# The merged heads of each tile transposed by a DMA from SBUF to SBUF

**Trace summary.** The page is one execution under the profiler, slowest core; times in us unless marked ns, Lnnn a source line. Parts: engine busy times, 40 slices in busy tenths (PEclk is TensorE's granted clock), DMA queues, the critical chain, the costliest instruction groups (busy, mean ns, idle before and its releaser), DMA issues.

```text
span 1879.7 us, 34452 instructions; the slowest of 8 cores (1871.4 to 1879.7 us)
## 1 busy us (share of the span) xinstructions
PE 1713.5 (91%) x12538; PEld 848.1 (45%) x12538; DVE 926.5 (49%) x1673; ACT 793.7 (42%) x1364; POOL 61.1 (3%) x81
## 2 busy tenths in 40 slices
PE   5887898889888888887689999999999999999998
PEld 2443444444444444444334444444444444444444
DVE  1476688868767777766423232332323333233212
ACT  2567878868768888886621010110101101011010
POOL 0101000000000000000100000000000000000000
PEclk8998999999999999997799999999999999999999
DMA  9954333333235221139792301103021030210201
GB/s 274 293 167 116 87 116 116 116 105 94 71 70 116 71 72 60 49 82 174 131 193 51 124 12 68 67 1 123 12 79 57 3 121 12 79 56 17 74 1 67
DMA packets 62628, 169.11 MB, mean 90 GB/s; under 512 B 5632, under 2 KB 22656, under 8 KB 62464
## 3 DMA queue, kind: packets, MB, share of 16 engines
q1 hardware_dynamic: 43904, 144.04, 22.6%
q0 software_dynamic: 18560, 22.87, 8.8%
HBM read 156.21 MB, written 33.55 MB: 101 GB/s over the span
## 4 chain that ended last, share of the span: by engine, by line
PE 65%; DVE 12%; issue 9%; ACT 9%; DMA 4%; DVEq 1%; ACTq 0%; SPq 0%; POOLq 0%
PE p_po L950 16%; PE p_pss L932 16%; PE p_pss L927 16%; ACT t_P L1167 5%; PE p_fb L763 5%; PE p_fb L728 4%; PE p_po L875 3%; DMA t_stage<-w_mod 2%; PE p_pss L684 2%; DVE t_P L1275 1%; DVE t_T L1221 1%; PE p_pss L854 1%; PE p_pss L848 1%; DVE t_qk_bf L1242 1%; DVE t_raw L1228 1%
## 5 line engine op out<-in xcount | busy, mean ns | idle before, releaser
L1182 ACT ACTIVATE t_sg<-p_pss 128x512 f32<-128x512 f32 x176 | 105.1, 597 | 783.4 <-PE p_pss L927 765.8
L1167 ACT ACTIVATE t_P<-p_pss 128x1024 bf16<-128x1024 f32 x378 | 379.8, 1017 | 109.3 <-PE p_pss L848 55.3
L932 PE MATMUL p_pss<-t_xn2T,t_wu 128*128 128x512 bf16 x1408 | 334.3, 380 | 6.3 <-DVE t_actT L1533 6.3
L927 PE MATMUL p_pss<-t_xn2T,t_wg 128*128 128x512 bf16 x1408 | 333.2, 380 | 0.0
L1533 DVE TENSOR_TENSOR t_actT<-p_pss,t_sg 128x512 bf16<-128x512 f32 x176 | 121.7, 691 | 410.8 <-PE p_pss L932 404.2
L950 PE MATMUL p_po<-t_wd,t_actT 128*128 128x512 bf16 x1408 | 305.2, 379 | 0.0
L728 PE MATMUL p_fb<-t_w_in_bf,t_xnT 128*128 128x512 bf16 (+1 forms) x1168 | 268.1, 364 | 4.7 <-ACT t_raw L1013 1.3
L932 PEld LDWEIGHTS p_pss<-t_xn2T,t_wu 128*128 128x128 bf16 x1408 | 138.0, 98 | 173.6 <-issue 8.4
L950 PEld LDWEIGHTS p_po<-t_wd,t_actT 128*128 128x128 bf16 x1408 | 137.8, 98 | 166.1
L927 PEld LDWEIGHTS p_pss<-t_xn2T,t_wg 128*128 128x128 bf16 x1408 | 136.7, 98 | 159.5 <-issue 0.8
L1544 DVE TENSOR_TENSOR t_tmp<-p_po,t_g_bc 128x512 f32<-128x512 f32 x64 | 44.3, 692 | 212.5 <-PE p_po L950 212.5
(11 more groups left out here) (153 smaller groups left out, 1488.0 us busy)
## 6 DMA issues: line engine op xcount, KB each, us to landing
t_stage<-w_mod SPq DMA_DIRECT2D x24, 1024.0 KB, 8.9
t_xt<-x SPq DMA_DIRECT2D x32, 512.0 KB, 5.1
t_xres<-x SPq DMA_DIRECT2D x32, 512.0 KB, 4.3
xs_scratch<-t_xres SPq DMA_DIRECT2D x32, 512.0 KB, 3.1
t_xin<-xs_scratch SPq DMA_DIRECT2D x32, 512.0 KB, 5.1
t_xrs<-xs_scratch SPq DMA_DIRECT2D x32, 512.0 KB, 4.2
out<-t_xrs SPq DMA_DIRECT2D x32, 512.0 KB, 2.7
t_ebias<-biasB POOLq DMA_DIRECT2D x21, 256.0 KB, 7.7
```

Source lines behind the costliest of these rows:

```text
L927: mm = e.matmul(pg[J % 2], wg[g][:, k, jj * 128:(jj + 1) * 128], xn2T[blk % 2][:, k, :], start=(k == 0), stop=(k == 7))
L932: mm = e.matmul(pu[J % 2], wu[g][:, k, jj * 128:(jj + 1) * 128], xn2T[blk % 2][:, k, :], start=(k == 0), stop=(k == 7))
L1167: e.activation(P[:, G % RP, :], pss[G % 2][:], AF.Exp).then_inc(s_P, 1)
L1182: e.activation(sg[:], pg[J % 2], AF.Silu).then_inc(s_sg, 1)
```

**Old kernel.**

| what | us |
|---|---|
| time, median of 3 runs | 1881.05 (1880.3 to 1883.88) |
| the profiled execution: span of the slowest core | 1879.7 |
| spans of the 8 cores | 1871.4 to 1879.7 |
| PE busy, of the span | 1713.5 (91%) |
| DVE busy | 926.5 (49%) |
| ACT busy | 793.7 (42%) |
| within 300 to 700 us: PE, DVE, ACT busy of 400 | 349.54, 303.86, 313.93 |
| mean busy share of the DMA engines within 300 to 700 us | 0.31 |
| granted TensorE clock, mean of the cores | 0.973 to 0.976 |

**Computes.**

```
def _merge(o_a, o_b, g_a, g_b, w_out):
    return jnp.concatenate([_rms_norm(o_a, g_a), _rms_norm(o_b, g_b)], axis=-1) @ w_out

h = _modulate(_rms_norm(x, norm1_g), sh1, sc1)
...
o_a = _window_gqa_latent(q_a, k_a, v_a, k_ac, v_ac, sink_a)      # (SEQ, 512)
o_b = _neighbourhood_latent(q_b, k_b, v_b, k_bc, v_bc, rpb_b)    # (SEQ, 512)
x_new = x + g1 * _merge(o_a, o_b, on_a, on_b, w_out)
h2 = _modulate(_rms_norm(x_new, norm2_g), sh2, sc2)
x_new = x_new + g2 * _swiglu(h2, w_gate, w_up, w_down)
```

**Change tried.** SP issues one transposing DMA from `m_bf` to `mT` per tile, at the head of a turn's SP work. The eight TensorE transposes, their PSUM bank and the VectorE copy are gone; the projection waits for the DMA, and so does the next write of `m_bf`. TensorE's turn has one piece less, and the PSUM banks are dealt out anew without the "mT" uses.

```diff
             uses += [("chunk", x, 3)]
         if 0 <= x - 1 < NX and it <= LAG:
             uses += [("keys", x - 1)]
-        if 0 <= m < NT:
-            uses += [("mT", m)]
         if x < NX:
             uses += [("chunk", x, 4)]
         if 0 <= x - 1 < NX and it > LAG:
...
             uses += [("xnT", (it + 1) // 2, 1)]
         if 0 <= m < NT:
             uses += [("out", m, 1)]
-    uses += [("mT", NT - 1), ("out", NT - 1, 0), ("out", NT - 1, 1)]
+    uses += [("out", NT - 1, 0), ("out", NT - 1, 1)]
     uses += [("xn2T", t) for t in range(4, NT)]
     early = uses.index(("chunk", LAG, 0))
     return {u: i % 6 if i < early else i % 2 for i, u in enumerate(uses)}
...
         d_xt = [sem("d_xt0"), sem("d_xt1")]
         d_rope = [sem("d_rope0"), sem("d_rope1")]
         d_xres, d_xs = sem("d_xres"), sem("d_xs")
+        d_mT = sem("d_mT")
         d_wg = [sem("d_wg%d" % g) for g in range(NG)]
         d_wu = [sem("d_wu%d" % g) for g in range(NG)]
         d_wd = [sem("d_wd%d" % g) for g in range(NG)]
...
         d_out = [sem("d_out0"), sem("d_out1")]
 
         s_slab, s_col, s_T, s_C, s_QX, s_QY = sem("s_slab"), sem("s_col"), sem("s_T"), sem("s_C"), sem("s_QX"), sem("s_QY")
-        s_mTp, s_OP, s_S, s_PV = sem("s_mTp"), sem("s_OP"), sem("s_S"), sem("s_PV")
+        s_OP, s_S, s_PV = sem("s_OP"), sem("s_S"), sem("s_PV")
         s_tr2, s_pg, s_pu, s_pd = sem("s_tr2"), sem("s_pg"), sem("s_pu"), sem("s_pd")
 
         s_sil, s_esink, s_row, s_eC, s_P, s_eb = sem("s_sil"), sem("s_esink"), sem("s_row"), sem("s_eC"), sem("s_P"), sem("s_eb")
...
                                                                      sem("s_rope"), sem("s_raw"), sem("s_red"), sem("s_qk"), sem("s_acc"))
         s_eQX, s_eQY, s_mk, s_den, s_rcp, s_oA, s_oB = (sem("s_eQX"), sem("s_eQY"), sem("s_mk"), sem("s_den"), sem("s_rcp"),
                                                        sem("s_oA"), sem("s_oB"))
-        s_mA, s_mB, s_emT, s_x = sem("s_mA"), sem("s_mB"), sem("s_emT"), sem("s_x")
+        s_mA, s_mB, s_x = sem("s_mA"), sem("s_mB"), sem("s_x")
         s_xn2, s_xn2T, s_hid, s_y1, s_y = sem("s_xn2"), sem("s_xn2T"), sem("s_hid"), sem("s_y1"), sem("s_y")
 
         s_vone, s_rg = sem("s_vone"), sem("s_rg")
...
             def store_x(m):
                 sp.wait_ge(s_x, 2 * m + 2)
                 e.dma_start(out=xs_d[m * 128:(m + 1) * 128, :], in_=xres[:]).then_inc(d_xs, 16)
+
+            def transpose_merged(m):
+                sp.wait_ge(s_OP, 2 * m)
+                sp.wait_ge(s_mA, m + 1)
+                sp.wait_ge(s_mB, m + 1)
+                e.dma_start_transpose(out=mT[:], in_=m_bf[:]).then_inc(d_mT, 16)
 
             def load_xin(t):
 
...
             load_slab(10)
             for it in range(LAST):
                 m = it - LAG - 1
+                if 0 <= m < NT:
+                    transpose_merged(m)
                 if NX - 2 <= it < NX + 2:
                     load_xin(it - NX + 2)
                 if it + 4 < NX:
...
                     load_slab(16)
                     load_slab(17)
 
+            transpose_merged(NT - 1)
             load_xin(4)
             load_xin(5)
             store_x(NT - 1)
...
                     tr = e.transpose(bank[:, j * 128:(j + 1) * 128], qk_bf[:, 512 + j * 128:640 + j * 128], idb[:])
                 tr.then_inc(s_QY, 1)
 
-            def merge_transposes(m):
-                bank = bf(banks.take(pe, ("mT", m), s_emT, m + 1))
-                pe.wait_ge(s_mA, m + 1)
-                pe.wait_ge(s_mB, m + 1)
-                for k in range(8):
-                    tr = e.transpose(bank[:, k * 128:(k + 1) * 128], m_bf[:, k * 128:(k + 1) * 128], idb[:])
-                tr.then_inc(s_mTp, 1)
-
             def out_projection(m, h):
                 bank = banks.take(pe, ("out", m, h), s_x, 2 * m + h + 1)
-                pe.wait_ge(s_emT, m + 1)
+                pe.wait_ge(d_mT, 16 * (m + 1))
                 pe.wait_ge(s_fold, 8)
                 for k in range(8):
                     mm = e.matmul(bank[:], mT[:, k, :], w_out[:, k, h * 512:(h + 1) * 512], start=(k == 0), stop=(k == 7))
...
 
             def pieces(it):
 
-                return 16 + 2 * (it % 2 and it < NX - 1) + (it == 16) + 2 * (it == 21) 
+                return 15 + 2 * (it % 2 and it < NX - 1) + (it == 16) + 2 * (it == 21) 
 
             def idle(count):
                 for _ in range(count):
...
                     if 0 <= xq < NX:
                         key_transposes(xq)
                     yield
-                if 0 <= m < NT:
-                    merge_transposes(m)
-                yield
                 yield from chunk(x, 4) if x < NX else idle(2)
 
                 if it > LAG:
...
                         mm = e.matmul(pu[J % 2], wu[g][:, k, jj * 128:(jj + 1) * 128], xn2T[blk % 2][:, k, :], start=(k == 0), stop=(k == 7))
                     mm.then_inc(s_pu, 1)
 
-                    if blk == 0 and j == 1:
-                        merge_transposes(NT - 1)
                     if blk == 0 and j in (2, 3):
                         for _ in out_projection(NT - 1, j - 2):
                             pass
...
                     dve.wait_ge(s_rs1, n + LAG + 4)
                 else:
                     dve.wait_ge(s_rs2, n + LAG + 1)
-                dve.wait_ge(s_mTp, n)
+                dve.wait_ge(d_mT, 16 * n)
                 e.tensor_scalar(m_bf[:, g * 512:(g + 1) * 512], o_sb[:, 8 * g:8 * g + 8, :].rearrange("p h d -> p (h d)"), (rs2[:, 26:27], rs1[:, 1:2])[g],
                                 None, ALU.mult).then_inc(mine, 1)
-
-            def take_mT(m):
-                src = banks6[TURN["mT", m]]
-                dve.wait_ge(s_mTp, m + 1)
-                dve.wait_ge(s_OP, 2 * m)
-                e.tensor_copy(mT[:].rearrange("p k t -> p (k t)"), bf(src)).then_inc(s_emT, 1)
 
             def residual(m, h):
                 src, cs = banks6[TURN["out", m, h]], slice(h * 512, (h + 1) * 512)
...
                 yield
                 if 0 <= xq < NX and it <= LAG:
                     take_keys(xq)
-                if 0 <= m < NT:
-                    take_mT(m)
                 if x < NX:
                     rope_add(x)
                 if 0 <= n < NT:
...
                     dve.wait_ge(s_pd, 8 * blk)
                     dve.wait_ge(s_PV, G0[NT])
                     e.tensor_tensor(actT[:, j, :], pu[J % 2], sg[:], ALU.mult).then_inc(s_hid, 1)
-                    if J == 1:
-                        take_mT(NT - 1)
                     if J in (2, 3):
                         residual(NT - 1, J - 2)
                 for tt in range(4):
```

**Effect.** New time over old: 1.0113, so slower.

| what | us |
|---|---|
| time after, median | 1903.95 (from 1901.08) |
| time before, beside it | 1882.3 (1880.3 to 1883.88) |
| ratio after / before | 1.0113, 95% interval 1.0098 to 1.0128 |
| spans of the 8 cores in the profiled execution | 1892.9 to 1901.6 |

What follows compares the result with a forecast made beforehand. No engine was taken as full; the attention chain of exponentials, merge and projection bounds the time. Each turn, 3.8 us late less 0.8 saved is 3.0 us; 31 turns add 93 us, giving 1974 us, range 1868 to 2190.

Steps and rivals of the forecast that it cites:

- the delay in every turn: Attention stage: the transpose lands 3.8 us late per turn; less 0.8 us saved, 3.0 us over 31 turns gives 93 us.
- Where the path lies: Attention stage: the chain runs from ScalarE's exponentials through VectorE's merge to TensorE's projection; a late mT holds back TensorE.
- How long the transpose takes in an ordinary turn: Between last merge and projection: 4.2 us for the xres load plus 5.2 us for the transpose, 9.4 us against 5.65.
- What is saved per turn: Attention turn: eight TensorE transposes, a VectorE copy and the wait for the merge go, saving 0.8 us on the chain.
- The last tile, beside the FFN's weight loads, adds little: End of the attention stage: the last tile's transpose beside weight loads was put at little, without a number.
- The other side, 1868 us if the transpose lands in the room: Attention turns: transpose overlaps the xres load, lands within 5.65 us, half of 0.8 us is kept 31 times; chance of faster 0.11.
- A reading beside the sum: Attention stage: the turn repeats about every 24 us, read from the merges of 485.77 and 510.89 us.

**Why the prediction had the right side for the wrong reason.**

The forecast was 1974 us, slower by 93, with a range of 1868 to 2190; measured were 1904 us, slower by 21. The side came out by luck: the delay in every turn that made up the whole 93 us did not occur, and the loss came from a place that the prediction put at little. Main cause of the measured outcome: three of the 32 transposing DMAs, those of tiles 27, 29 and 31, ran beside the loads of the FFN weights and landed after 14 to 20 us in place of 4.3 to 5.8 us. With the last five tiles put back on TensorE the kernel was 0.6% faster than before (0.9936), with only those five by DMA 1.7% slower (1.0168). With all tiles by DMA but the weight loads moved away from the last five transposes, none of these five landed later than 6.8 us, and the time was that of the kernel before (1.0009).

- **Where the path lies: right.** The merge, the transpose and the projection are on the chain, and a late mT stops TensorE. It stood 11.4 us for tile 27, 11.3 for tile 29 and 19.3 for tile 31.
- **How long the transpose takes in an ordinary turn: wrong, and this is the step that failed.** The prediction added the landing time of the xres load ahead of it (4.2 us) and its own estimated landing time (5.2 us) to 9.4 us, against 5.65 us of room between merge and projection. It landed in 4.3 to 5.8 us with the xres load ahead, and in 2.9 us for tile 0, with nothing just ahead. So the load ahead costs it 1.4 to 2.9 us and not its whole 4.2 us: of a landing most is a latency that overlaps with the neighbour's (the packets of the transpose take 1.2 us of it), and the two landing times do not add. The 5.2 us was too high as well: it was the landing of a load issued 0.8 us behind another, so it held the queue already, which was then counted a second time. The trace of the kernel before had it in hand: two 512 KB loads and one of 64 KB, issued within 1.3 us, landed after 4.2, 5.2 and 5.0 us, not after the sum. The 3.8 us per turn that were to be late, 31 times, did not exist: TensorE waited 3 us in all for mT in tiles 0 to 26.
- **What is saved per turn: right in kind, half in size.** 0.8 us per turn was counted; 10.0 us in the 26 turns from tile 0 to tile 26 is 0.38 us. As I read it, part of that work was off the chain, and in every other turn the projection waits for its place in the program anyway (the gap from merge to projection is 6.76 us after and 6.96 before for the even tiles from 16 to 22, against 5.3 and 5.64 for the odd ones).
- **"The last tile, beside the FFN's weight loads, adds little": wrong.** It was the dearest of all, 19.3 us, and tiles 27 and 29 met two earlier bursts of such loads. The conflict was named and waved through without a number; the DMA row of the page of the kernel before shows 9, 7 and 9 tenths busy from 846 to 987 us, against 1 to 3 in most slices of the attention stage ahead of that:

```profile
DMA  9954333333235221139792301103021030210201
```

- **The other side, 1868 us if the transpose lands in the room: what happened in tiles 0 to 26.** Keeping the DMA for these alone gives about 12 us less than before, which is what that rival had put on the whole change.
- **A reading beside the sum:** the two merges that were to show a turn of about 24 us lie 25.1 us apart; nothing in the forecast hangs on it.

The waits grew by more than the time, where the prediction had expected little of a delay to be absorbed. After 845 us TensorE waited 45.5 us for mT, but the stretch from tile 26 to the end became only 28.8 us longer, for waits of the kernel before went under in the new ones. Such a one is this: TensorE waits for VectorE's `actT`, and VectorE had stood 15.1 us until a t_xin load landed (23.3 us in the kernel after, beside TensorE's wait of 19.3 us):

```profile
963.43 3.57 PE L932 MATMUL p_pss<-t_xn2T,t_wu 128*128 128x512 bf16 x8 [6.29 <-DVE t_actT L1533]
```
```profile
961.83 0.75 DVE L1376 TENSOR_SCALAR t_xn<-t_xin,t_rs 128x1024 bf16<-128x1024 f32 x1 [15.07 <-DMA t_xin<-xs_scratch]
```

**What to carry to other kernels.**

In this kernel a transpose moved from TensorE to the DMA queues was nearly free (3.0 us of waiting in 27 turns) where the queues were quiet and its landing fitted the room that the program already had; it is to be judged by the turn with the fullest queues, not by the mean one. Lay it beside the DMA row of the page and keep TensorE's transpose where a bulk load runs. When DMAs stand in one queue, take the landing time of a pair from rows that show a pair, and do not add up single ones; a landing read behind another DMA holds the queue already.

**What the runs showed of the hardware.**

Packets of two queues take turns, about one for one: for tile 27, 1,096 weight packets started between the first and the last of the 1,024 of the transpose. In the quiet turn the 256-byte packets of the transpose took 18 ns each (median of the packet records, 300 to 800 us), 64 for each of the 16 engines, 1.2 us together. Beside the weight loads one took 31 ns and a weight packet of 1,024 bytes 96 ns (medians); an estimate from these is 64 x (31 + 96) ns, 8.1 us, and for tile 27 they ran 8.8 us, from 854.1 to 863.0 us. The rest of its 15.5 us is mostly the time ahead of its first packet, 6.1 us against 2.3 in the quiet turn, since the xres packets ahead had waited until 851.4. The xres load, in packets of 4,096 bytes, lost less: it landed after 8.1 us in place of 4.1, the transpose after 15.5 in place of 4.6. The Trainium skill, "DMA: Bandwidth & Descriptors", section "Issuing engines are not separate DMA queues", says that DMAs from any engine run on the same 16 DMA engines and interleave; this trace agrees, and these are its numbers.

The transpose moves fewer bytes per time than the plain loads of this kernel: 256 bytes in 18 ns is 14 bytes per ns, 4,096 bytes in 159 ns is 26. The Trainium skill, "Advanced Engine Details and Errata", section "X-Bar Transpose (TRN2)", expects about 90% of a plain copy; this case measures 55% by the packets, against 4,096-byte packets from HBM, and the measurement decides. It did not matter for the time, since the packets are 1.2 us of a landing of 4.6 us.

TensorE's granted clock was lower where the waits were: 0.73 in 900 to 1000 us after and 0.85 before. The projection that ended the wait of 19.3 us ran at half the speed of the next one, that is at 1.2 and 2.4 GHz (timeline of the kernel after, 955 to 1000 us):

```profile
977.36 3.57 PE L763 MATMUL p_fb<-t_w_out_bf,t_mT 128*128 128x512 bf16 x8 [19.31 <-DMA t_mT<-t_m_bf]
...
984.73 1.89 PE L763 MATMUL p_fb<-t_w_out_bf,t_mT 128*128 128x512 bf16 x8
```
